# Folding the modulation sums: transposes with sums over the free dimension, or products with one column of ones

## The chip, the cores and the metric

The kernel runs on one core of one Trainium2 chip. The metric is the device time of one execution in microseconds (us). Engine names are those of the profile: PE is TensorE's matrix products, PEld its loads of stationary operands, DVE is VectorE, ACT ScalarE, POOL GpSimd, SP SyncE.

## The reference, cut to what matters

Two blocks of two layers each run on one sequence of 256 tokens with 1024 features, all in float32: latent attention, a gated convolutional feed-forward layer (FFN), block attention (MoBA), a second FFN, then a layer with windowed and forgetting attention and a recurrent (LRU) layer. Every layer is modulated by vectors that come from a conditioning vector `c`:

```
c_act = silu(c)                                   # (1, 1024)
mod   = (c_act @ mod_w[i] + mod_b[i]).reshape(B, 6, D)
hin   = x * (1 + mod[:, 1]) + mod[:, 0]           # shift and scale: one value for each feature
x     = layer_norm(ALPHA * x + mod[:, 2] * y, ...)  # gate
```

The second block does the same with `ada_w_2` (1024 by 3072 for each layer) and `ada_b_2`. So each modulation is a product of a vector with a large matrix, plus a bias. A shift or a scale is wanted as a column (128 partitions by 8: one value for each feature, with the features on the partitions); a gate is wanted as a row that is repeated on all partitions.

## The kernel before

**The products.** Weights of the layers come in chunks by SP's DMA queue into `raw`. ACT rounds each to `w_hi` (L1220), DVE takes the remainder as `w_lo` (L1777), and PE forms three products for every pair of tiles (L600 to L602 with features on the partitions, L606 to L608 with tokens there).

**The modulations.** Their matrices come by POOL's queue, 128 rows at a time, into `modraw`. DVE multiplies each piece by that piece's 128 values of `c_act` (one for each partition) and adds it to a sum of 128 by up to 2048 (`modulate`, L1806 and L1809). The eight pieces are added element by element, so each column of the sum still has to be added over the 128 partitions. That last addition is the *fold*. The sums are in 11 groups (`g` 0 to 10); each lies in one of the tiles `modsum`, `of`, `kk` or `bias`, and a fold takes it in parts of 512 columns.

**The fold, two ways.** A part of a gate (listed in `row_parts`) is multiplied by a 128 by 128 tile of ones (L693), which leaves the sum on every partition of a PSUM bank; DVE adds it to the bias row in `grow` (L1824). A part of a shift or scale is turned instead: PE transposes its four blocks of 128 by 128 into one bank (L698), so that the column's 128 values lie along the free dimension, and DVE sums each block there (L1827), giving 128 by 4 values in `modc`. When the group's last own part is done, DVE waits for its sums and adds the bias columns (L1836, a `link`: an instruction and a wait for its end).

Columns are folded for groups 1, 2, 4, 5, 6, 7 and 9, in 20 parts; group 0 has its own code (L2143 to L2158). Two parts are always folded together, so there are ten pairs:

- group 1 in the latent attention (PE's `mla_beside`, step 3), together with two gate parts;
- group 2 in the projection after it (`out_projection`), between the row units and the last three units;
- group 4 in the first FFN, at its iterations 8 and 9, and group 7 likewise in the second FFN: PE folds after the second half of the `ffn_w_in` products and before the `ffn_w_out` products of the iteration before;
- group 5 behind MoBA's eighth input chunk (its gate parts behind the seventh);
- group 6 in MoBA's output projection;
- group 9 in the forgetting attention, at steps 4 and 6 on PE.

On both engines the order of the work is the order of the code; the two sides meet by semaphores. `fold_turned` counts PE's parts, `fold_summed` those that DVE has summed. PE waits for `fold_summed` before it writes a bank again and before work that uses the same banks, as at the start of a norm (`norm_turns`) or ahead of the first row unit (`mla_beside`, `fgt_beside`).

Of the kernel before, what the change touches and what calls it, by code (L numbers as in the profile page):

```python
# [16 lines left out]
P = 128  # L17
# [25 lines left out]
ALU = mybir.AluOpType  # L43
ACT = mybir.ActivationFunctionType
AX = mybir.AxisListType
# [163 lines left out]
def build(nc, w, consts, out):  # L209
# [40 lines left out]
    with ExitStack() as ctx:  # L250
        def sb(name, shape, dt=F32):
            return ctx.enter_context(nc.sbuf_tensor(name, shape, dt))
# [3 lines left out]
        def sem(name):  # L256
            if name not in sems:
                sems[name] = ctx.enter_context(nc.semaphore(name))
            return sems[name]
# [22 lines left out]
        modc = sb("modc", [P, NG * 16])  # L282
        lncol = sb("lncol", [P, 12 * KT])
        nstat = sb("nstat", [P, 2 * 24])
        ones = sb("ones", [P, P])
# [8 lines left out]
        bank = [ctx.enter_context(nc.psum_tensor(f"bank{i}", [P, 512], F32)) for i in range(8)]  # L294


        def tiles(t, a, b):
            return t[:, a * S:b * S]
# [14 lines left out]
        def vtile(t, n, a=0, b=P):  # L313
# [15 lines left out]
        modacc = [of[:, :] if g in (3, 5, 7) else kk[:, 8 * S:12 * S] if g == 2 else bias[:, 4 * S:8 * S] if g == 10  # L329
                  else modsum[:, :] for g in range(NG)]  # L330
# [60 lines left out]
        pcol = {}  # L391
        for b, rows in enumerate(PB):
            at = b * P
# [49 lines left out]
        def row_halves(ap):  # L443
            return ap.rearrange("p (n c) -> p n c", n=2)

        def first_slot(k):
            return modraw[:, k // 2, k % 2 * D:k % 2 * D + D] if k < 4 else (vv, of)[k // 2 - 2][:, k % 2 * D:k % 2 * D + D]
# [4 lines left out]
        def of_half(ap, i):  # L452
            return ap.rearrange("p (n h c) -> p n h c", n=2, h=2)[:, :, i]
# [134 lines left out]
        def _(pe):  # L588
# [96 lines left out]
            def fold(g, b, parts=range(4)):  # L685

                pe.wait_ge(sem("mod_summed"), mod_end[g])
                for part in parts[:mod_width[g] // (4 * P)]:
                    n = fold_n[0]
                    if n >= len(b):  # L690
                        pe.wait_ge(sem("fold_summed"), n - len(b) + 1)
                    if part in row_parts.get(g, ()):
                        ins = pe.matmul(bank[b[n % len(b)]][:, :], ones[:, :], modacc[g][:, part * 512:part * 512 + 512],  # L693
                                        start=True, stop=True)
                    else:
                        for i in range(4):
                            at = (4 * part + i) * P
                            ins = pe.transpose(bank[b[n % len(b)]][:, i * P:(i + 1) * P], modacc[g][:, at:at + P], ident)  # L698
                    ins.then_inc(sem("fold_turned"), 1)
                    fold_n[0] += 1  # L700
# [7 lines left out]
            def norm_turns(n):  # L708
# [5 lines left out]
                if n in (2, 4, 5):  # L714
                    fold({2: 6, 4: 8, 5: 10}[n], (2, 3), (2, 3) if n == 2 else (0, 1))
                    fillers = 0
# [114 lines left out]
            def out_projection(name, g=None, parts=range(4)):  # L831

                u0 = unit0(name, 0)
                for kt in range(row_units[name], KT - TAIL):
                    row_unit(name, kt)
                if g is not None:
                    fold(g, (0, 1), parts)
                for kt in range(KT - TAIL, KT):
                    start_unit(u0 + kt)
                    pe.wait_ge(sem("o_ready"), heads[name][kt])  # L840
                for t, h in BLOCKS:
                    for kt in range(KT - TAIL, KT):
                        ins = row_block(u0 + kt, (o_hi, o_lo), kt, t, h, False, kt == KT - 1)
                        if (t, h) == BLOCKS[-1] and kt < KT - 1:
                            ins.then_inc(sem("w_used"), 1)
                    ins.then_inc(sem("w_used" if (t, h) == BLOCKS[-1] else "acc_done"), 1)

            def ffn(l):
                for i in range(FI + 1):
# [9 lines left out]
                    if l == 0 and i == 5:  # L859
                        fold(3, (2, 3))  # L860
# [31 lines left out]
            for m in range(KT):  # L892
                for t in range(2):
                    at = (m % 2) * S + t * P
                    ins = pe.transpose(bank[4 + m // 2][:, at:at + P], x[:, t * D + m * P:t * D + (m + 1) * P],
                                       ident)
                ins.then_inc(sem("x_turned"), 1)
            pe.wait_ge(sem("params_in"), 16 * N_PARAM)
            for b, rows in enumerate(PB):
                n = sum(r[1] for r in rows)  # L900
                ins = pe.transpose(bank[b // 4][:, (b % 4) * P:(b % 4) * P + n], prow[0:n, b * P:(b + 1) * P],
                                   cst[0:n, C_ID:C_ID + n])
# [11 lines left out]
            for j in range(2):  # L914
                for i in range(4):
                    at = (8 * j + i) * P
                    ins = pe.transpose(bank[2 + j][:, i * P:(i + 1) * P], modsum[:, at:at + P], ident)
# [15 lines left out]
            def rank_sum(j):  # L933
# [3 lines left out]
                for m in range(2):  # L937
# [18 lines left out]
                      stop=True).then_inc(sem("bias_turned"), 1)  # L956
# [12 lines left out]
            for i, at in enumerate((C_DUP, C_DUPS)):  # L969
                ins = pe.matmul(bank[4][:, i * S:(i + 1) * S], cst[0:64, at:at + P], tiles(kk, 4, 5)[0:64, :],  # L970
                                start=True, stop=True)
# [147 lines left out]
            for t in range(2):  # L1119
                ins = pe.transpose(bank[4][:, S + t * P:S + (t + 1) * P], tiles(kk, 9, 10)[:, t * P:(t + 1) * P],  # L1120
                                   ident)
# [5 lines left out]
                      skip_group_check=True)  # L1127
            pe.matmul(bank[7][:, S + P:2 * S], f_wide[:, P:2 * P], not_later, start=False, stop=True,
                      skip_group_check=True).then_inc(sem("f_summed"), 1)
# [630 lines left out]
        def _(dve):  # L1760
            nxt, mod_n, fold_n, chain = [split0], [0], [0], [0]

            def link(ins):

                chain[0] += 1
                ins.then_inc(sem("vec_step"), 1)
                dve.wait_ge(sem("vec_step"), chain[0])
# [13 lines left out]
            def product(*key):  # L1781
# [5 lines left out]
            fold_bias = {0: ("mod_b", 0, 16), 1: ("mod_b", 24, 8), 2: ("mod_b", 32, 8), 4: ("mod_b", 48, 16),  # L1787
                         5: ("mod_b", 72, 8), 6: ("mod_b", 80, 8), 7: ("ada_b", 0, 16), 9: ("ada_b", 24, 16)}
# [24 lines left out]
            def fold(g, b, parts=range(4)):  # L1813

                width = mod_width[g] // (4 * P)
                rows = row_parts.get(g, ())
                for part in parts[:width]:
                    n = fold_n[0]
                    dve.wait_ge(sem("fold_turned"), n + 1)
                    src = bank[b[n % len(b)]][:, :]  # L1820
                    if part in rows:
                        dve.wait_ge(sem("grow_in"), 16 * gate_of[g] + 16)
                        dst = grow[:, part % 2 * 512:part % 2 * 512 + 512]
                        dve.tensor_tensor(dst, src, dst, ALU.add).then_inc(sem("fold_summed"), 1)  # L1824
                    else:
                        at = 16 * g + 4 * part
                        dve.tensor_reduce(modc[:, at:at + 4], src.rearrange("p (i c) -> p i c", i=4),  # L1827
                                          AX.X, ALU.add).then_inc(sem("fold_summed"), 1)
                    fold_n[0] += 1
                own = [part for part in range(width) if part not in rows]  # L1830
                if not own or own[-1] not in parts:
                    return
                dve.wait_ge(sem("fold_summed"), fold_n[0])
                name, r, n = fold_bias[g]
                at = 16 * g + 4 * own[0]
                link(dve.tensor_tensor(modc[:, at:at + n], modc[:, at:at + n], pcol[name][:, r:r + n], ALU.add))  # L1836

            def mod8(g, half):
                return modc[:, 16 * g + 8 * half:16 * g + 8 * half + 8]
# [224 lines left out]
            def ffn(l):  # L2064
                w01 = pcol[f"conv_w{l}"]
                for i in range(FI):
# [26 lines left out]
                    if l == 1 and i == 1:  # L2093
                        fold(6, (2, 3), (2, 3))
                    if l == 0 and i == 5:
                        fold(3, (2, 3))
                    if i in (FI - 3, FI - 2):
                        fold((4, 7)[l], (2, 3), (0, 1) if i == FI - 3 else (2, 3))
# [32 lines left out]
            for k in range(KT):  # L2131
                acc, src = of_half(modsum[:, :], 0), row_halves(first_slot(k))
                dve.wait_ge(sem(f"first_in{k}"), 16)
                if k == 0:
                    ins = dve.tensor_scalar(acc, src, c_act[:, 0:1], None, ALU.mult)
                else:
                    dve.wait_ge(sem("first_summed"), k)
                    ins = dve.scalar_tensor_tensor(acc, src, c_act[:, k:k + 1], acc, ALU.mult, ALU.add)
# [16 lines left out]
            for part in (1, 3):  # L2155
                n = fold_n[0]
# [138 lines left out]
            for h in range(2):  # L2295
                for side in range(2):
                    dst = vv[:, :].rearrange("p (t n f) -> p t n f", t=2, n=12)[:, :, 2 * h + side,
                                                                               side * 64:(side + 1) * 64]
                    src = bank[4][:, S:2 * S].rearrange("p (t f) -> p t f", t=2)[:, :, h * 64:(h + 1) * 64]
# [248 lines left out]
```

## Time and profile before

| | |
|---|---|
| median of 3 runs | 887.49 us (886.9 to 888.95) |
| the profiled execution | 888.87 us; span of its instructions 887.1 us |
| PE busy | 838.9 us (95%) |
| PEld busy | 764.1 us (86%) |
| DVE busy | 720.8 us (81%) |
| ACT busy | 507.1 us (57%) |
| POOL busy | 76.5 us (9%) |
| granted TensorE clock | 0.999 of full speed |

The span runs from the first to the last instruction. PEld overlaps PE. Matrix products are pipelined and their ends are modelled, so the busy time of PE is an upper view; for how fast a group of them runs, the distance between starts is read. Busy shares are means over stages with different limits; the chain of waits, followed back from the last instruction, says which engine set the end in each stretch.

### The profile page before, as it was taken

Reading aid. Unit: us, or ns where it says so; the run is one execution under the profiler, and the core shown is the slowest. Engines: PE = TensorE matmul, PEld = TensorE weight load, DVE = VectorE, ACT = ScalarE, POOL = GpSimd, SP = SyncE. Lnnn points to the kernel's source line nnn. Section 1 sums busy time; section 2 is a strip of 40 time slices with the busy share of each in tenths; the row PEclk is TensorE's granted clock in tenths of the full one; section 3 lists DMA queues with packets and bytes.
Section 4 is the critical chain, followed back from the end, with each engine's and each line's share of the span. In section 5 each row is a group of like instructions: output and inputs, shape, how many; then the busy total and the mean of one; then the engine's idle time right before and its main releaser. Section 6 shows DMA issues by size and latency. Waiting matters only on the chain.

```text
span 887.1 us, 14810 instructions
## 1 busy us (share of the span) xinstructions
PE 838.9 (95%) x5685; PEld 764.1 (86%) x5685; DVE 720.8 (81%) x1144; ACT 507.1 (57%) x877; POOL 76.5 (9%) x121
## 2 busy tenths in 40 slices
PE   3999999999999999999999999999989899999986
PEld 3777879999999989999789999999869799879974
DVE  4778988888878878889888888777678877889896
ACT  2227657454445465458475454454475767856994
POOL 2110100010000000023000003120000000100000
PEclk9999999999999999999999999999999999999999
DMA  9998865778887758986946879988634685745531
GB/s 318 366 334 294 285 217 169 256 265 303 298 315 270 255 174 284 382 319 209 338 137 214 294 251 301 291 252 279 204 115 151 214 279 192 230 150 185 179 137 48
DMA packets 124998, 216.31 MB, mean 244 GB/s; under 512 B 12507, under 2 KB 98247, under 8 KB 118784
## 3 DMA queue, kind: packets, MB, share of 16 engines
q1 hardware_dynamic: 108156, 133.48, 44.9%
q0 software_dynamic: 13808, 73.51, 23.4%
q10 hardware_dynamic: 2964, 8.37, 2.9%
q8 instruction: 46, 0.75, 0.3%
q14 instruction: 24, 0.20, 0.1%
HBM read 214.18 MB, written 1.15 MB: 243 GB/s over the span
## 4 chain that ended last, share of the span: by engine, by line
PE 59%; DVE 19%; ACT 9%; DMA 8%; issue 4%; SPq 0%; DVEq 0%; ACTq 0%
PE bank L600 10%; PE bank L602 10%; PE bank L601 10%; PE bank L606 6%; PE bank L608 6%; PE bank L607 6%; DVE w_lo L1777 4%; DMA modraw<-in_mod_w 3%; DVE modsum L1809 3%; DMA raw<-in_moba_w_in 2%; ACT w_hi L1220 2%; DMA vv<-in_mod_w 1%; DVE prob L1870 1%; DVE kk L2405 1%; PE bank L693 1%
## 5 line engine op out<-in xcount | busy, mean ns | idle before, releaser
L1777 DVE TENSOR_TENSOR w_lo<-raw,w_hi 128x1024 fp32r<-128x1024 f32 (+1 forms) x236 | 276.1, 1205 | 58.6 <-ACT w_hi L1220 58.2
L600 PE MATMUL bank<-h_hi,w_hi 128*128 128x256 f32 x1072 | 306.0, 285 | 1.5 <-ACT w_hi L1220 0.9
L602 PE MATMUL bank<-h_hi,w_lo 128*128 128x256 f32 x1072 | 303.2, 283 | 0.0
L601 PE MATMUL bank<-h_lo,w_hi 128*128 128x256 f32 x1072 | 303.2, 283 | 0.0
L1220 ACT ACTIVATE w_hi<-raw 128x1024 fp32r<-128x1024 f32 (+1 forms) x236 | 236.8, 1037 | 62.1 <-DMA raw<-in_moba_w_in 21.1
L600 PEld LDWEIGHTS bank<-h_hi,w_hi 128*128 128x128 f32 x1072 | 205.6, 192 | 3.4 <-issue 1.3
L601 PEld LDWEIGHTS bank<-h_lo,w_hi 128*128 128x128 f32 x1072 | 205.6, 192 | 1.0 <-issue 0.2
L602 PEld LDWEIGHTS bank<-h_hi,w_lo 128*128 128x128 f32 x1072 | 205.5, 192 | 0.0
L606 PE MATMUL bank<-w_hi,o_hi 128*128 128x512 f32 x304 | 121.2, 399 | 6.6 <-issue 2.1
L608 PE MATMUL bank<-w_hi,o_lo 128*128 128x512 f32 x304 | 118.6, 390 | 0.0
L607 PE MATMUL bank<-w_lo,o_hi 128*128 128x512 f32 x304 | 118.5, 390 | 0.0
L1809 DVE SCALAR_TENSOR_TENSOR modsum<-modraw,small,modsum 128x2048 f32<-128x2048 f32 (+1 forms) x39 | 79.8, 2046 | 7.6 <-DMA modraw<-in_mod_w 5.4
L606 PEld LDWEIGHTS bank<-w_hi,o_hi 128*128 128x128 f32 x304 | 57.2, 188 | 20.0 <-issue 7.7
L608 PEld LDWEIGHTS bank<-w_hi,o_lo 128*128 128x128 f32 x304 | 57.1, 188 | 12.3
L607 PEld LDWEIGHTS bank<-w_lo,o_hi 128*128 128x128 f32 x304 | 57.2, 188 | 10.8 <-issue 0.2
L1404 ACT ACTIVATE kk<-kk 128x512 f32<-128x512 f32 x22 | 13.9, 632 | 73.7 <-DVE kk L2081 73.7
L537 POOL DMA_DIRECT2D modraw<-in_mod_w x48 | 25.6, 533 | 345.4 <-DVE modsum L1809 130.8
L537 POOL DMA_DIRECT2D modraw<-in_ada_w x32 | 17.5, 545 | 327.2 <-DVE modsum L1809 131.4
L1809 DVE SCALAR_TENSOR_TENSOR of<-modraw,small,of 128x2048 f32<-128x2048 f32 (+1 forms) x21 | 41.9, 1994 | 2.2 <-issue 0.6
L1410 ACT ACTIVATE o_hi<-kk 128x512 fp32r<-128x512 f32 x22 | 13.9, 632 | 45.1 <-DVE kk L2085 41.0
L1399 ACT ACTIVATE kk<-bank,cols 128x256 f32<-128x256 f32 x44 | 22.4, 559 | 29.8 <-PE bank L602 29.8
L2088 DVE TENSOR_TENSOR o_lo<-kk,o_hi 128x512 fp32r<-128x512 f32 x22 | 15.2, 693 | 16.7 <-ACT o_hi L1410 16.7
(328 smaller groups left out, 1247.7 us busy)
## 6 DMA issues: line engine op xcount, KB each, us to landing
raw<-in_ffn_w_in SPq DMA_DIRECT2D x88, 512.0 KB, 6.1
modraw<-in_mod_w POOLq DMA_DIRECT2D x32, 1024.0 KB, 6.7
raw<-in_ffn_w_out SPq DMA_DIRECT2D x44, 512.0 KB, 7.6
modraw<-in_ada_w POOLq DMA_DIRECT2D x16, 1024.0 KB, 5.3
raw<-in_attn_w_in SPq DMA_DIRECT2D x26, 512.0 KB, 5.1
raw<-in_moba_w_in SPq DMA_DIRECT2D x24, 512.0 KB, 9.7
modraw<-in_mod_w POOLq DMA_DIRECT2D x20, 512.0 KB, 5.0
modraw<-in_ada_w POOLq DMA_DIRECT2D x16, 512.0 KB, 5.1
```

The source lines that it names most:

```text
L537: pool.dma_start(modraw[:, half, base + at:base + at + src.shape[1]], src).then_inc(sem(mod_sem[n]), 16)
L600: pe.matmul(dst, cut(hi(u)), a_hi, start=first, stop=False, skip_group_check=True)
L601: pe.matmul(dst, cut(hi(u)), a_lo, start=False, stop=False, skip_group_check=True)
L602: return pe.matmul(dst, cut(lo(u)), a_hi, start=False, stop=last, skip_group_check=True)
L606: pe.matmul(dst, a_hi, cut(hi(u)), start=first, stop=False, skip_group_check=True)
L607: pe.matmul(dst, a_hi, cut(lo(u)), start=False, stop=False, skip_group_check=True)
L608: return pe.matmul(dst, a_lo, cut(hi(u)), start=False, stop=last, skip_group_check=True)
L1220: act.activation(hi(v), raw_unit(v), ACT.Copy).then_inc(sem("w_hi_ready"), 1)
L1399: act.activation(tiles(conv, s, s + 1), bank[0][:, t * S:(t + 1) * S], ACT.Identity, bias=cb[:, f:f + 1], scale=w2[:, 2 * FT + f:2 * FT + ...
L1777: dve.tensor_tensor(lo(v), raw_unit(v), hi(v).bitcast(F32), ALU.subtract).then_inc(sem("w_lo_ready"), 1)
L1809: ins = dve.scalar_tensor_tensor(acc, src, ck, acc, ALU.mult, ALU.add)
L2088: dve.tensor_tensor(tiles(o_lo, s, s + 2), tiles(gated, s, s + 2), tiles(o_hi, s, s + 2).bitcast(F32), ALU.subtract).then_inc(sem("ff_g_re ...
```

## The change

For the groups above 0, PE no longer transposes the blocks of a shift or scale. Each block of 128 by 128 is the stationary operand of a product whose moving operand is one column of ones, so the sum over the partitions comes out as one column of the bank; four products give the part's 128 by 4 values. DVE reads these four columns and adds the bias columns in the same instruction, into `modc`; the sum over the free dimension and the separate bias addition go. DVE's `fold` now waits for its own last instruction at the end of every call, gate parts included; before, it returned without that wait unless the call had the group's last own part. Group 0, the gate parts, all DMAs and the places of all folds stay as they are.

```diff
@@ PE, fold
+                    elif g:
+                        for i in range(4):
+                            at = (4 * part + i) * P
+                            ins = pe.matmul(bank[b[n % len(b)]][:, i:i + 1], modacc[g][:, at:at + P], ones[:, 0:1],
+                                            start=True, stop=True, skip_group_check=True)
                     else:
                         for i in range(4):
                             at = (4 * part + i) * P
@@ DVE, fold
                     else:
-                        at = 16 * g + 4 * part
-                        dve.tensor_reduce(modc[:, at:at + 4], src.rearrange("p (i c) -> p i c", i=4),
-                                          AX.X, ALU.add).then_inc(sem("fold_summed"), 1)
+                        name, r, _ = fold_bias[g]
+                        first = min(p for p in range(width) if p not in rows)
+                        at, r = 16 * g + 4 * part, r + 4 * (part - first)
+                        dve.tensor_tensor(modc[:, at:at + 4], src[:, 0:4], pcol[name][:, r:r + 4],
+                                          ALU.add).then_inc(sem("fold_summed"), 1)
                     fold_n[0] += 1
-                own = [part for part in range(width) if part not in rows]
-                if not own or own[-1] not in parts:
-                    return
                 dve.wait_ge(sem("fold_summed"), fold_n[0])
-                name, r, n = fold_bias[g]
-                at = 16 * g + 4 * own[0]
-                link(dve.tensor_tensor(modc[:, at:at + n], modc[:, at:at + n], pcol[name][:, r:r + n], ALU.add))
```

## Rows read from the trace of the kernel before

**Rows 1.** The page: busy time of each engine, its share and its instructions.
```profile
PE 838.9 (95%) x5685; PEld 764.1 (86%) x5685; DVE 720.8 (81%) x1144; ACT 507.1 (57%) x877; POOL 76.5 (9%) x121
```

**Rows 2.** A stretch of the first FFN: length, then each engine's busy time (instructions), granted clock, DMA.
```profile
270.00:300.00 30.00, 30.00 (x219) 28.41 (x218) 24.27 (x29) 13.82 (x18) 1.51 (x3) 1.00 0.87 311
```

**Rows 3.** Chain of waits, pieces at the folds: start, length, what.
```profile
93.18 0.87 PE bank L698 x8
...
120.50 1.21 DVE modc L1827 x2
...
609.50 0.87 PE bank L698 x8
...
764.13 1.28 DVE modc L1827 x2
...
767.38 1.20 DVE modc L1827 x2
```

**Rows 4.** Instructions of L698, then of L693: duration min/median/max in ns, times.
```profile
L698 PEld LDWEIGHTS bank<-cst,modsum x56: 138/140/143, 38.1 to 766.1; 128*128 128x128 f32 x56
L698 PE MATMUL bank<-cst,modsum x56: 270/272/300, 38.1 to 766.2; 128*128 128x128 f32 x56
...
L693 PEld LDWEIGHTS bank<-modsum,ones x12: 186/188/190, 91.2 to 639.0; 128*128 128x128 f32 x12
```

**Rows 5.** Weight loads in order of time: start, length, kind, count, idle before.
```profile
39.12 0.09 PEld L955 LDWEIGHTS bank<-prob,relb 33*8 33x8 f32 x2 [0.17 <-issue]
...
91.19 0.30 PEld L693 LDWEIGHTS bank<-modsum,ones 128*128 128x128 f32 x2 [0.20 <-DVE modsum L1809]
...
656.85 0.19 PEld L600 LDWEIGHTS bank<-h_hi,w_hi 128*128 128x128 f32 x1 [1.10 <-issue]
656.96 0.19 PEld L601 LDWEIGHTS bank<-h_lo,w_hi 128*128 128x128 f32 x1
657.08 0.19 PEld L602 LDWEIGHTS bank<-h_hi,w_lo 128*128 128x128 f32 x1
...
662.80 0.20 PEld L1113 LDWEIGHTS bank<-cst,prob 16*128 16x128 f32 x2
```

**Rows 6.** Weight loads by shape: busy, mean ns.
```profile
L928 PEld LDWEIGHTS bank<-kk,raw 128*64 128x64 f32 x16 | 2.0, 136 | 1.6 <-issue 0.7
```

**Rows 7.** DVE's groups by line and shape: busy, mean ns | idle before.
```profile
L1827 DVE TENSOR_REDUCE modc<-bank 128x4 f32<-128x512 f32 x20 | 12.8, 682 | 1.8 <-PE bank L698 1.8
...
L1824 DVE TENSOR_TENSOR grow<-bank,grow 128x512 f32<-128x512 f32 x12 | 7.7, 682 | 0.0
...
L1836 DVE TENSOR_TENSOR modc<-modc,cols 128x8 f32<-128x8 f32 x4 | 0.7, 168 | 0.1
...
L2145 DVE COPY lncol<-modc 128x4 f32<-128x4 f32 x2 | 0.3, 170 | 0.1
```

**Rows 8.** Order of time at group 2's fold, PE: start, length, idle before.
```profile
117.19 1.04 PE L698 MATMUL bank<-cst,kk 128*128 128x128 f32 x8
118.38 0.47 PE L606 MATMUL bank<-w_hi,o_hi 128*128 128x512 f32 x1 [0.15 <-DVE o_lo L2054]
...
126.66 1.54 PE L705 MATMUL bank<-o_hi 128*128 128x256 f32 x10
129.31 0.85 PE L705 MATMUL bank<-o_hi 128*128 128x256 f32 x5 [1.11 <-DVE prob L1870]
```

**Rows 9.** Order of time at group 9's fold, DVE.
```profile
760.19 0.29 DVE L2027 CUSTOM_DVE_ANT_0 prob<-bank,cst 128x128 f32<-128x128 f32 x1 [0.62 <-PE bank L771]
...
762.92 1.28 DVE L1809 SCALAR_TENSOR_TENSOR bias<-modraw,small,bias 128x1024 f32<-128x1024 f32 x1 [0.66 <-DMA modraw<-in_ada_w]
```

**Rows 10.** The same stretch, PE.
```profile
764.07 0.60 PE L771 MATMUL bank<-kk,qz 128*128 128x256 f32 x2
...
765.48 1.04 PE L698 MATMUL bank<-cst,modsum 128*128 128x128 f32 x8
...
768.62 0.50 PE L606 MATMUL bank<-w_hi,o_hi 128*128 128x512 f32 x1 [1.12 <-DVE modc L1827]
```

## The prediction, made before the result was known

> **What bounds the kernel now.** I read the busy times first: PE is busy 95% of the span, DVE 81%, ACT 57% [rows 1]. That alone would make PE's instructions dear and DVE's cheap, but a share is a mean over stages, so I went to the stretches. In a part of the first FFN that holds two folds, PE is busy for all 30.00 of 30 us while DVE is busy 24.27 [rows 2]. Then I followed the chain of waits and looked for the folds in it. Of the ten pairs of parts, seven lie on the chain as PE's transposes, 0.87 us each for eight of them: group 1 (93.18), both pairs of group 4, group 5, group 6, both of group 7 (the last at 609.50). Three lie on it as DVE's sums, 1.20 to 1.28 us a pair: group 2 and both pairs of group 9 [rows 3]. So the change must be priced twice: on PE at seven places, on DVE at three.
>
> **What it does on DVE.** Removed are 20 sums of 682 ns and seven bias additions of about 0.17 us; added are 20 additions of 128 by 4 [rows 7]. No row shows an addition that small out of PSUM. From below it costs 0.1 us (half of it hidden under its neighbour), from above 0.68, the duration of the 128 by 512 addition out of PSUM; I take 0.17, since an operation on 128 by 4 takes 170 ns in SBUF and one on 128 by 8 takes 168, so that below some size the elements no longer count [rows 7]. Where DVE is on the chain, a pair gives back 1.21 + 0.20 (the bias addition and its wait, about 0.03 over its 168 ns) less 0.36 (two small additions and their wait), which is 1.05 us. Behind each new wait at the end of a fold call, DVE's next piece of a modulation or of `w_lo` is queued, and PE or POOL waits for those. Eight calls get a wait that they did not have, at some 0.1 us each (the last of two adds overlaps its follower by about that). Five of these (group 3, the gate parts of 5 and 6, the first calls of 4 and 7) fall where PE has the chain, and one is priced with group 9 below; the two for the gates of groups 8 and 10 I put at nothing, and at most at 0.2.
>
> **What it does on PE.** Removed are 80 transposes. Eight of them take 0.87 us on the chain, 0.109 each [rows 3]. Added are 80 products in float32 (not the rounded form). A float32 product of this program runs in two passes, each with its own weight load: the gate parts that are folded from `modsum` are six, and they show twelve loads [rows 4]. So 80 products are 160 loads and 160 passes of one column. The moving side shrinks from 128 columns to one, but the stationary side is the same 128 by 128 block, now loaded twice, and in a slower form: 188 ns for a load as product against 140 as transpose [rows 4].
>
> What counts is how close loads can follow each other. Loads overlap in their records, so the distance of their starts is read, at places where nothing was running before. Two float32 loads of 128 columns after an idle time fill 0.30 us together; less one load's 0.188 that is 0.11 between starts. In the rounded form after an idle time, the starts 656.85, 656.96 and 657.08 are 0.11 and 0.12 apart. Two loads of eight columns fill 0.09 in all, so it is the columns that cost [rows 5]: 64 columns take 136 ns against 188 for 128, 0.81 ns a column, or 0.10 for 128 [rows 4, 6]. Two transposes with only 16 moving columns are another case: 0.20 for both less 0.14 for one, 0.06 apart [rows 4, 5]; that is the transposing load, which the new code no longer uses. I take 0.115 a pass. A pair is then 16 x 0.115 = 1.84 us in place of 0.87: 0.97 more. The bounds are 0.06 a pass (a pair 0.96, so 0.1 more) and 0.188 a pass, no overlap at all (a pair 3.01, 2.14 more). Below the 0.06 a pass might fall to almost nothing, were the load hidden; then a pair saves up to 0.87.
>
> The Trainium skill speaks of this in TensorE: Matmul & The Clock Gate, section "Back-to-back issue gap": a stream of loads and products at 128 columns is said to keep about 81 ns a product, and an isolated narrow one about 25. The starts 0.11 apart here are slower than both; whether a stream of narrow ones does better, no run here shows. FP8 and Floating Point Precision, section "TensorE Precision Notes", gives true float32 four passes; the trace has two loads a product, and by four the pair would be 32 x 0.115 = 3.68 us.
>
> **Place by place.**
> - Group 4 (two pairs), 5, 6, 7 (two pairs): PE has the chain ahead and behind, and DVE's folds have room, so each adds 0.97. In all 5.8 us.
> - Group 1 adds 0.97 to PE until group 2's fold. There, DVE comes 0.97 later but gives back 1.05. PE folds group 2 between 117.19 and the products at 118.38, which had to wait 0.15 for DVE [rows 8]; now the longer fold sets their start, near 120.1, 1.7 later. They ended near 126.66, and PE's fillers waited for DVE until 129.31 [rows 8], so about 1.9 us of cover swallow the 1.7. The two groups together: nothing, give or take 0.2.
> - Group 9: the first pair on PE delays the scores behind it by 0.97, and DVE waited for those already, 0.62 at 760.19. DVE's next stop was the landing of a modulation piece, 0.66 of waiting at 762.92 [rows 9], which takes up most of that. Then DVE is quicker by about 0.9, but meets the late scores again (764.07 plus 0.97). The second pair on PE starts at 765.48, ends 1.9 later than before (its own 0.97 and the 0.97 ahead of it), near 768.3, and DVE can end its two additions near 768.6. Before, PE went on at 768.62 [rows 10]. So both sides of this fold cancel: nothing, give or take 0.5.
>
> No DMA is moved, and SP's, POOL's and ACT's orders are untouched; transfers are released by DVE and PE and move along with them.
>
> The sum is 5.8 us: span 887.1 to 892.9, and the profiled execution's 888.87 (1.8 over its span) to 894.7. That execution lies 1.4 above the median of the runs, 887.49; on the median, 893.3 us.
>
> **The rivals.**
> 1. *Narrow products stream faster than the loads I could see* (0.06 a pass, as with the narrow transposes). For it: that row, and that no row shows this very form. Against it: the transposing load is shorter, 140 ns against 188. Six pairs at +0.1 make 0.6; group 2 gives back 0.9, group 9 about 1.2 as DVE no longer waits for PE: 1.5 faster, 886.0. At 0.08 a pass, between that row and the 0.11, a pair is 1.28, 0.41 more: 2.5 at the six, 0.6 back at group 2 and again at group 9, so 888.8. The skill's 81 ns (the section named above) would give the same.
> 2. *The product's time follows its moving columns, and the loads are hidden.* This is the way to a faster kernel: its place is the seven pairs on PE, and it decides once a pass is under 0.05 us. At 0.025, between that and the 0.01 or so by which the loads of eight columns follow each other [rows 5], a pair is 0.40: 0.47 less at six pairs, 2.8; 1.5 at groups 1 and 2; 1.7 at group 9: 881.5. Against it is that loads after an idle time, with no product in the way, still keep 0.11.
> 3. *Loads do not overlap, as each one-column product must hand over the array before the next load*, 0.188 a pass, or there are more passes. Six pairs at 2.14 are 12.8; groups 1 and 2 overrun their cover by 2.4; group 9 adds 2: 904.7.
> 4. *The sums on DVE were the true bound at all ten pairs*, so that the change gives 1.05 at each: 877. The chain has PE there, and group 5's and 6's sums waited for PE, so I give it almost nothing.
> 5. The change may hit the granted clock: thin products leave PE less to do for 2 us at a time. The clock is 1.00 in the FFN [rows 2], and no row shows such products; I count this into the third.
>
> **How the numbers follow.** The forecast, 0.10 to 0.13 a pass, has 0.70: its own range runs from 891.5 to 896. The third has 0.08. The first has 0.12, spread from 886 to 889.5, the second and fourth together 0.10. A range of 885.7 to 897.5 leaves out the second, the fourth and the third, about 0.18. About 0.2% (1.8 us) can be told from no change here: faster than 885.7 is the second and fourth with a little of the first, 0.12; from there to 889.3 is most of the first, 0.12; slower is the rest, 0.76.
>
> **What would show it.** Two weight loads for each of the 80 products, starting 0.11 to 0.12 apart, and 1.75 to 1.95 us on the chain for a pair in the FFNs; DVE's additions near 0.17 us; PE no longer waiting for DVE's sums ahead of the first `attn_o` unit; the distance from the first FFN's start to the start of its norm grown by 1.9 us, as in the second. Loads closer than 0.07, a pair under 1.2 us, or a shift in the FFNs under 1 us would make the prediction wrong, as would a gain at group 9 above 1 us.

## The result

The changed kernel takes 891.89 us (median of 6 runs, 891.31 to 895.22) against 887.39 us for the kernel before: 1.0047 times as long, 95% interval 1.0031 to 1.0063. Timed once more, in a later round, it took 893.1 us against 888.0, 1.0079 (1.0047 to 1.0111); a seventh run of that round, 946.67 us at a granted clock of 0.847, is in a slower state and left out. The ratios here and below are estimated from all the runs that are kept and are not the quotients of the medians. The kernel is slower, as forecast (893.3). Where 5.8 us were forecast, the medians give 4.5 and 5.1, the ratios 4.2 and 7.0: the timings do not tell 4.2 from 5.8, so the sizes below are read from the traces.

The busy times show the trade. This is the page of the changed kernel: its span, then busy time of each engine.

```profile
span 889.7 us, 14964 instructions
...
PE 846.5 (95%) x5765; PEld 773.0 (87%) x5765; DVE 710.1 (80%) x1137; ACT 506.5 (57%) x877; POOL 76.7 (9%) x121
```

Against [rows 1] DVE is 10.7 us less busy and PE 7.6 us more: 80 products and 80 loads more than before, since each float32 product runs in two passes. The instructions of L698, now the products (those whose sums lie in `modsum`), and of L1834, the new additions (count, duration min/median/max in ns):

```profile
L698 PEld LDWEIGHTS bank<-ones,modsum x96: 188/192/192, 91.7 to 771.1; 128*128 128x128 f32 x96
L698 PE MATMUL bank<-ones,modsum x96: 164/250/250, 92.2 to 771.1; 128*128 128x1 f32 x96
...
L1834 DVE TENSOR_TENSOR modc<-bank,cols x20: 143/154/163, 93.9 to 771.4; 128x4 f32<-128x4 f32 x20
```

Where 56 transposes stood there are 96 passes, two for each of 48 products (group 0's eight transposes stay, at another line), and a load takes 192 ns instead of 140 [rows 4]. An addition takes 154 ns instead of 682 [rows 7]. The chain of waits at the folds, to be laid beside [rows 3] (start, length, what):

```profile
92.33 1.68 PE bank L698 x16
117.35 1.68 PE bank L698 x16
276.86 1.68 PE bank L698 x16
...
610.88 1.68 PE bank L698 x16
761.76 1.68 PE bank L698 x16
769.70 1.68 PE bank L698 x16
```

All ten pairs are now on the chain as PE's work, 1.68 us each; the three places where DVE's sums stood on it are gone. The chain's share of PE rose from 59% to 69% and DVE's fell from 19% to 13%. The folds are the smaller part of that: on PE they go from 7 x 0.87 = 6.1 us of the chain to 16.8, some 1% of the span. Much of the rest comes from the stretch behind the first FFN, where the chain ran through transfers and now runs through PE (the last experiments below). An engine was relieved, and the work went to the one that already set the end.

**Where the time went.** The distance between the same two instructions in both traces tells it place by place. The marks are the starts of the gate products (L693) of the groups named, DVE's first read of a norm's input (L1870, now L1871), and MoBA's first scores on DVE. The table gives each distance less that of the first profile of the kernel before, in us:

| kernel | start to fold 1 | folds 1, 2, to norm | group 3 to end of FFN 1 (fold 4) | FFN 1 to group 5 | fold 5, to scores | MoBA, fold 6 | FFN 2 (fold 7) | group 8 to 10 (fold 9) | LRU |
|---|---|---|---|---|---|---|---|---|---|
| changed | -0.85 | -0.40 | +1.82 | -1.12 | +0.90 | -0.04 | +1.87 | +0.97 | -0.68 |
| changed, again | +0.46 | -0.43 | +1.82 | -1.11 | +0.85 | +0.73 | +1.86 | +0.91 | -0.41 |
| before, again | -0.55 | +0.01 | 0.00 | -0.27 | 0.00 | -0.06 | +0.03 | -0.46 | +0.40 |
| PE's part alone | +0.16 | +0.85 | +1.83 | -1.13 | +0.82 | +0.02 | +1.86 | +0.75 | -0.68 |
| DVE's part alone | +2.25 | -1.30 | -0.04 | -0.27 | 0.00 | -0.66 | +0.01 | -0.88 | -0.12 |
| group 2 alone | -0.19 | -1.26 | -0.04 | +0.11 | -0.01 | -0.31 | +0.03 | +0.06 | -0.13 |
| group 2 alone, again | -1.01 | -1.27 | -0.03 | +0.12 | -0.01 | -0.60 | +0.01 | -0.70 | -0.14 |
| groups 2 and 9 | +3.14 | -1.26 | -0.03 | -1.11 | +1.02 | -1.07 | +0.02 | -0.01 | +0.78 |
| delay in FFN 1 | +0.13 | -0.02 | +6.94 | -0.84 | 0.00 | -0.68 | +0.01 | -0.36 | -0.68 |
| delay in FFN 2 | -0.23 | -0.03 | -0.03 | -0.30 | 0.00 | -0.49 | +7.01 | +0.11 | -0.76 |
| 64 columns | -0.70 | -0.98 | +0.68 | -0.84 | +0.34 | -0.66 | +0.75 | -0.15 | -0.47 |
| 16 columns | +3.13 | -1.50 | -0.39 | -0.06 | -0.20 | -0.88 | -0.34 | -0.48 | -0.50 |
| 128 moving columns | -0.50 | -0.41 | +1.78 | -1.11 | +0.88 | +0.12 | +1.83 | +0.63 | -0.65 |

(Left out are two pieces: behind the second FFN, where nothing differs, and from the first norm to group 3, which is 0.12 to 0.14 longer in the six profiles whose group 2 has both products of 128 stationary columns and DVE's additions, and within 0.04 in the others. The last column ends with the span, which is known to 0.1.) The FFN columns repeat to 0.05 us over all kernels that leave them alone: there PE holds the chain, and a pair of folds can be weighed. The first and the last columns, MoBA's, and that of groups 8 to 10 scatter by half a microsecond or more in kernels that change nothing there: their transfers land differently in each execution. The two profiles of the changed kernel lie 2.6 and 4.8 us over the first of before, and much of that difference is the first column.

### The profile page after: what moved, and what is told of

Read it like the earlier page. It is cut to its first block, busy times and chain, and to the rows that moved or that the text cites. A ratio compares the mean times of both kernels' runs of the same rounds, so it can differ in the third digit from the quotient of the medians.

```text
span 889.7 us, 14964 instructions
## 1 busy us (share of the span) xinstructions
PE 846.5 (95%) x5765; PEld 773.0 (87%) x5765; DVE 710.1 (80%) x1137; ACT 506.5 (57%) x877; POOL 76.7 (9%) x121
## 4 chain that ended last, share of the span: by engine, by line
PE 69%; DVE 13%; ACT 9%; DMA 5%; issue 3%; POOL 0%; DVEq 0%; ACTq 0%; POOLq 0%
PE bank L600 11%; PE bank L602 11%; PE bank L601 11%; PE bank L606 8%; PE bank L608 7%; PE bank L607 7%; DMA modraw<-in_mod_w 4%; DVE w_lo L1782 3%; DVE modsum L1814 2%; PE bank L698 2%; ACT w_hi L1225 1%; PE bank L989 1%; DVE kk L2406 1%; PE bank L806 1%; PE bank L693 1%
```

## The experiments

**The two parts alone.** PE's products with DVE's old sums, and PE's old transposes with DVE's new additions:

```diff
# pe_part_alone: changed PE fold; DVE as before
+ dve.tensor_reduce(modc[:, at:at + 4], src.rearrange("p (i c) -> p i c", i=4), AX.X, ALU.add)
# dve_part_alone: transposes; changed DVE fold
+ dve.tensor_tensor(modc[:, at:at + 4], src[:, 0:4], pcol[name][:, r:r + 4], ALU.add)
```

> PE's products with one column as in the changed kernel, DVE's sums over the free dimension and its bias additions as before (they read the whole bank, of which only four columns are new, so the modulations are not the reference's). My theory, loads 0.105 us apart that PE pays where it has the chain: group 1 adds 0.85 and nothing comes back at group 2, the six pairs of groups 4 to 7 add 0.9 each, group 9 adds about 0.4: +6.7 us, 894. The rival, that DMA-paced stretches behind the first FFN and in MoBA take back about 1 us each of a delay ahead of them: +4.7 to +5.7, 892 to 893.

> PE's transposes as before, DVE's additions of four columns as in the changed kernel (they leave out the sum over the free dimension). My theory: 1.1 us come back at group 2 and about 1 at group 9, nothing elsewhere, since PE has the chain there: -2.1 us, 885.3. A rival, that DVE's folds bound all ten pairs: -10 us, 877. If the new waits cost DVE what the additions save: no change.

PE's part alone: 893.61 us against 889.0, 1.0066 (1.0044 to 1.0088), about +5.9 us. DVE's part alone: 886.47, 0.9975 (0.9956 to 0.9994), about -2.2 us. The first was put at +6.7 and the second at -2.1; the rival of ten DVE-bound folds (-10) falls. For the first, both my theory and its rival lie in the interval, and the trace shows some of each: the FFNs are 1.83 and 1.86 longer, but the stretch behind the first is 1.13 shorter. The change is the sum of a loss on PE and a gain on DVE that comes only where DVE had the chain.

**What a pass costs.** Three kernels change the shape of the product: half the stationary columns, sixteen of them, or 128 moving columns.

```diff
# half_columns (sixteen_columns: 16 in place of 64)
- pe.matmul(bank[b[n % len(b)]][:, i:i + 1], modacc[g][:, at:at + P], ones[:, 0:1], ...)
+ pe.matmul(bank[b[n % len(b)]][0:64, i:i + 1], modacc[g][:, at:at + 64], ones[:, 0:1], ...)
# wide_moving; DVE reads the first column of each block
+ pe.matmul(bank[b[n % len(b)]][:, i * P:(i + 1) * P], modacc[g][:, at:at + P], ones[:, :], ...)
```

> The changed kernel with stationary blocks of 128 by 64 in place of 128 by 128: each product leaves out half of its columns. My theory, that the load of the stationary columns is what a pass costs: 0.05 us a pass, a pair at 0.85 as with transposes, so only DVE's savings remain: 885.4. The rival, that a pass costs a fixed 0.105 for issue and for handing over the array: 891.9 as the changed kernel.

> The changed kernel with stationary blocks of 128 by 16: each product leaves out 112 of its 128 columns. With 128 columns a pass took 0.105 us and with 64 it took 0.064. If the load's columns go on to count (0.00064 us each), 16 columns take 0.033 a pass and a pair 0.53. If 0.064 was a floor that has nothing to do with columns, a pair stays at 1.02, and the time equals that of the half blocks.

> The changed kernel with 128 moving columns of ones in place of one. My theory: the moving columns hide the load or are hidden by it, 0.11 us a pass in place of 0.105, a pair 1.75: 892.4. The rival, that moving columns and load add up: 0.21 a pass, a pair 3.4, and about 903.

Timed: half the columns 889.23 us against 888.92, 0.9998 (0.9981 to 1.0016); sixteen columns 884.77 against 888.0, 0.9962 (0.9942 to 0.9982); 128 moving columns 892.03 against 888.92, 1.0055 (1.0035 to 1.0075). The first pair of group 4 shows it best; these are PE's instructions there in time order (start, length, line, operands, count), one fence for each kernel: before, changed, half columns, sixteen columns, 128 moving.

```profile
277.69 0.28 PE L602 MATMUL bank<-h_hi,w_lo 128*128 128x256 f32 x1
277.81 1.03 PE L698 MATMUL bank<-cst,modsum 128*128 128x128 f32 x8
278.60 0.47 PE L606 MATMUL bank<-w_hi,o_hi 128*128 128x512 f32 x1
```

```profile
276.58 0.28 PE L602 MATMUL bank<-h_hi,w_lo 128*128 128x256 f32 x1
276.70 1.84 PE L698 MATMUL bank<-ones,modsum 128*128 128x1 f32 x16
278.40 0.47 PE L606 MATMUL bank<-w_hi,o_hi 128*128 128x512 f32 x1
```

```profile
276.05 0.28 PE L602 MATMUL bank<-h_hi,w_lo 128*128 128x256 f32 x1
276.26 1.09 PE L698 MATMUL bank<-ones,modsum 128*64 128x1 f32 x16
277.28 0.50 PE L606 MATMUL bank<-w_hi,o_hi 128*128 128x512 f32 x1
```

```profile
279.34 0.28 PE L602 MATMUL bank<-h_hi,w_lo 128*128 128x256 f32 x1
279.55 0.55 PE L698 MATMUL bank<-ones,modsum 128*16 128x1 f32 x16
280.03 0.50 PE L606 MATMUL bank<-w_hi,o_hi 128*128 128x512 f32 x1
```

```profile
276.90 0.28 PE L602 MATMUL bank<-h_hi,w_lo 128*128 128x256 f32 x1
277.02 1.95 PE L698 MATMUL bank<-ones,modsum 128*128 128x128 f32 x16
278.73 0.47 PE L606 MATMUL bank<-w_hi,o_hi 128*128 128x512 f32 x1
```

From the last product ahead to the first one behind, a pair takes 0.91 us before, 1.82 changed, 1.23 with half the columns, 0.69 with sixteen, 1.83 with 128 moving columns. So 128 moving columns cost no more than one (the time is what I expected, +4.9 us): the moving side is not what is paid. The stationary columns are. These are the loads in the same place, for 128, 64 and 16 of them:

```profile
276.58 1.88 PEld L698 LDWEIGHTS bank<-ones,modsum 128*128 128x128 f32 x16
```

```profile
276.26 1.01 PEld L698 LDWEIGHTS bank<-ones,modsum 128*64 128x64 f32 x16
```

```profile
279.54 0.46 PEld L698 LDWEIGHTS bank<-ones,modsum 128*16 128x16 f32 x16
```

They start 0.112, 0.058 and 0.025 us apart (the group's length less one load's duration, 192, 138 and 93 ns, over 15). The products, read in the same way, start 0.106, 0.060 and 0.026 apart; with 128 columns that mean is low because the first two start only 0.03 apart. For 64 columns I expected 0.05 a pass, a pair at 0.85 and 2.1 us back. The pass takes 0.058, and the first narrow product starts 0.21 us after the last wide one where 0.12 is usual, so the pair takes 1.23 and the time does not change. A fixed 0.105 or a floor at 0.064 are out as well: the cost goes down with the columns all the way, to 0.025 a pass and 0.69 a pair for sixteen, where 0.033 and 0.53 were expected. (A narrower block also has fewer rows in its result; these runs do not separate the two.) Sixteen columns give the kernel that I had described as the rival of hidden loads, 0.025 a pass, and it is faster than the kernel before, by 3.4 us where that rival had 6.0; but it sums an eighth of the columns. With all 128, the loads were not hidden, under one moving column or under 128.

**Where DVE has the chain.** The change for one or two groups only:

```diff
+PROD = (2,)        # groups_2_and_9: (2, 9)
-                    elif g:
+                    elif g in PROD:
```

> The change for group 2 alone. My theory: PE's longer fold lies under the wait for DVE, DVE gives back 1.1 us: 886.3. If the cover is too short: no change, 887.4, or slower.

> The change for group 2 alone once more, for its size. My theory: -1.1 us, 0.9988 of the kernel before; the first timing had 0.9974.

> The change for groups 2 and 9 alone, where DVE has the chain. My theory: 1.1 us back at group 2, and at group 9 PE's longer folds cancel DVE's savings: 886.3. The rival, that DVE's saving at group 9 arrives whole: 884.5.

Group 2 alone took 886.2 us against 889.0, 0.9974 (0.9959 to 0.9989), and the second time 887.69 against 888.0, 0.9995 (0.9973 to 1.0017). Both traces have the same 1.26 us less at that fold, lose 0.14 and 0.13 of it before group 3, and have nothing elsewhere that the kernel before does not show too. So I take 1.1 us as the gain, as expected, and the first timing as a lucky one. It is the fastest of the kernels that compute the whole, by a margin that the timings barely resolve. With group 9 as well: 887.64 against 888.92, 0.9990 (0.9968 to 1.0012): nothing added, as my theory said, and not the 884.5 of the rival. The distance of group 9 is -0.01, where DVE's part alone has -0.88. That column scatters by as much, so I read it closer to the fold, from DVE's last `modsum` piece ahead of it (750.30 before) to its first read of `kk` behind it (777.27 before): 26.02 us in DVE's part alone, 27.07 with groups 2 and 9. In the first profile it is 26.97. So DVE's additions save 0.95 there, and PE's longer folds cost 1.05.

The fold of group 2, DVE in time order, before and then changed:

```profile
120.41 1.28 DVE L1827 TENSOR_REDUCE modc<-bank 128x4 f32<-128x512 f32 x2
121.73 0.17 DVE L1836 TENSOR_TENSOR modc<-modc,cols 128x8 f32<-128x8 f32 x1
121.93 0.17 DVE L1844 TENSOR_SCALAR lncol<-modc 128x8 f32<-128x8 f32 x1
```

```profile
118.15 2.35 DVE L1782 TENSOR_TENSOR w_lo<-raw,w_hi 128x1024 fp32r<-128x1024 f32 x2
120.42 0.22 DVE L1834 TENSOR_TENSOR modc<-bank,cols 128x4 f32<-128x4 f32 x2
120.67 0.17 DVE L1845 TENSOR_SCALAR lncol<-modc 128x8 f32<-128x8 f32 x1
```

From the first sum to the norm's coefficients took 121.93 - 120.41 = 1.52 us, and takes 0.25 now. PE's fold starts at 117.19 in both; with 16 passes the last units start at 118.89 instead of 118.38 [rows 8], 0.5 us later. PE's fillers, which waited 1.11 for DVE before [rows 8], now run through without a wait: the cover is used up.

**Does a delay in an FFN arrive at the end?**

```diff
+                    if g in (4,):      # delay_after_moba: (7,)
+                        for i in range(16):
+                            pe.transpose(bank[b[n % len(b)]][:, i % 4 * P:(i % 4 + 1) * P], ident, ident)
```

> The kernel before, with 32 idle transposes ahead of each of the two pairs of group 4's fold in the first FFN: 3.5 us of PE twice. My theory, that a delay of PE in the FFN moves everything behind it: +7.0 us, 894.4. The rival, that the DMA-paced stretch of MoBA's input takes back about 1 us: 893.4; if that stretch is paced by transfers that do not wait for PE at all, less than 892.

> The kernel before, with the same 32 idle transposes ahead of each pair of group 7's fold, in the second FFN, behind MoBA. My theory: +7.0 us, 894.4, the same as with the delay in the first FFN. The rival, that the DMA-paced stretches between the two FFNs take back part of a delay: this one is 1 us or more slower than the delay in the first FFN.

> The kernel before, unchanged, timed and profiled once more: how much its DMA-paced stretches differ from one execution to another. If the changed kernel's shorter stretch between the first FFN and MoBA's seventh chunk (1.1 us less) is only such a difference, this profile shows it shortened as well in some way; if a delay ahead of the stretch is what shortens it, the stretch stays within 0.3 us of the first profile. The time itself: no change.

> The changed kernel once more: +4.5 us against the kernel before, with the two FFNs 1.82 and 1.87 us longer again, and group 5's stretch 0.9.

Expected were +7.0 us for each delay. The delay in the first FFN gives 894.5 us against 889.0, 1.0075 (1.0051 to 1.0098); that in the second 895.13 against 888.92, 1.0076 (1.0054 to 1.0098). The kernel before, again: 888.42 against 888.0, 1.0004 (0.9982 to 1.0026), with that stretch 0.27 us shorter, inside the 0.3 that I had set. The changed kernel, again, has the 1.82, 1.86 and 0.85 that were expected. The timings cannot tell the two delays apart. The traces can: of 6.94 us in the first FFN, 0.84 come back in the stretch up to group 5; behind the delay in the second FFN nothing like that is seen. In the table, all six profiles with a longer first FFN have that stretch 0.84 to 1.13 shorter. Of the seven others six are within 0.30 of the first profile; the seventh (groups 2 and 9) has -1.11 with a first FFN of the usual length, and loses 1.02 at once behind it. What goes in the changed kernel is a wait of PE at the end of the stretch, for the last piece of group 5's sum. Before, then changed:

```profile
372.67 0.70 PE L693 MATMUL bank<-of,ones 128*128 128x512 f32 x1 [0.97 <-DVE of L1809]
```

```profile
372.26 1.96 PE L693 MATMUL bank<-of,ones 128*128 128x512 f32 x4
```

In the kernel before that stretch hangs on transfers: two on its chain take 10.69 and 11.43 us. In the changed one the chain runs through PE's products there. This explains why the size of the delay hardly matters: about as much as PE waited can come back, and no more. From the norm's first read to these products it is 52.50 us before, and 51.37 to 51.38 in all five profiles in which PE does not wait there (changed, changed again, PE's part, 128 moving columns, groups 2 and 9); the other two with a longer FFN, the delay in it and the 64 columns, still wait 0.11 and 0.10 and stand at 51.66. Why the last piece of the sum comes earlier in these profiles I did not settle. As groups 2 and 9 show, it can without a longer FFN, so that the delay is its cause is likely and not shown.

## Why the prediction was right, and where its sizes were off

- *PE pays 0.97 a pair at six pairs.* Right in kind: two loads for each product, and the stationary load sets the pace. The new pair was also right in size: 0.115 a pass and 1.84 a pair were forecast, and the loads are 0.112 apart and the pair takes 1.82 between its neighbours. What was off is the old pair: its 0.87 is the piece on the chain, and between the same neighbours it takes 0.91. So a pair costs 0.91 more and six pairs 5.5 instead of 5.8: 1.82, 0.9 and 1.87 in the columns of folds 4, 5 and 7, and for fold 6, whose column scatters, 1.93 against 1.02 between the products beside it.
- *Groups 1 and 2 cancel.* They gain 0.4 up to the norm and 0.3 up to group 3, more than the 0.2 that the step allowed. Group 1 adds 0.85 and not 0.97, and DVE gives back 1.26 (group 2 alone), where 1.05 were counted: the sums, the bias addition and the wait took 1.52 and not 1.41, and two additions and their wait take 0.25 and not 0.36. The cover under PE's longer folds holds, as the step said, but only just: PE's part alone has only group 1's +0.85 there, and PE's wait for DVE is gone.
- *Group 9 cancels.* Right against the profile that the step was read from, and in the way described. DVE waited longer for the delayed scores, which swallowed its wait for the transfer [rows 9]; on PE the wait for DVE's sums ahead of the first `attn_o` unit, 1.12 [rows 10], is gone. These are DVE's instructions in the changed kernel (last in brackets: idle time before, and what ended it):

```profile
764.24 0.29 DVE L2028 CUSTOM_DVE_ANT_0 prob<-bank,cst 128x128 f32<-128x128 f32 x1 [1.55 <-PE bank L776]
...
766.23 1.28 DVE L1814 SCALAR_TENSOR_TENSOR bias<-modraw,small,bias 128x1024 f32<-128x1024 f32 x1
767.43 0.22 DVE L1834 TENSOR_TENSOR modc<-bank,cols 128x4 f32<-128x4 f32 x2
768.85 0.29 DVE L2028 CUSTOM_DVE_ANT_0 prob<-bank,cst 128x128 f32<-128x128 f32 x1 [1.20 <-issue]
...
771.42 0.16 DVE L1834 TENSOR_TENSOR modc<-bank,cols 128x4 f32<-128x4 f32 x1 [0.44 <-PE bank L698]
```

  The wait at the scores is 1.55 instead of 0.62, that at 766.23 is gone, and the last addition waits for PE. The column's +0.97 is mostly not the fold's: DVE is 3.11 us later than before at 750.30, ahead of the fold, after a wait of 0.65 for a transfer that the first profile does not have, and 3.27 later at 777.27, behind it: 0.16 for the fold. But this is in part luck. The wait of 0.66 for a transfer that the step counted as cover [rows 9] is not there in every execution. Six profiles leave this fold alone. Between these two marks the first takes 26.97 us and group 2 alone, which waits 0.89 and 0.83 for transfers, 27.15; the other four wait for a transfer at most 0.16 and take 26.37 to 26.48. The changed kernel takes 27.13 and 27.08, so beside those four it loses 0.6 to 0.8, just past the 0.5 that the step allowed.
- *"Transfers are released by DVE and PE and move along with them."* This step is the one that failed. The stretch behind the first FFN does not move along: 1.1 us come back there, and the sum had no term for it. With it the places add up to -0.3 + 1.8 - 1.1 + 0.9 + 0.9 + 1.9 + 0.2 = 4.3, or 4.8 with 0.7 for group 9, beside the 4.5 and 5.1 of the medians.
- *The rivals.* Faster streams, hidden loads, loads without overlap and four passes are all out by the 0.112 between loads and the two passes of each product; the granted clock of the profiled execution stayed at 0.999. That DVE bounds all ten folds is out by DVE's part alone.

The narrow transposes, 0.06 apart, were the right row to worry about: by the sum of the first rival, such a pace would have made the change a gain.

## What to carry to other kernels

A sum over the partitions by a product with one column is not a small product: here PE paid for loading the whole block, twice in float32, whether one column moved or 128. Leave the sum to an engine that has room, unless that engine holds the chain at that very place; of the ten pairs here, only that of group 2 was shown to gain. (The data as the moving operand, as the gate parts have it, was not tried for these columns; it leaves the sums along the free dimension.) Price an edit at each place where it occurs, by the engine that the chain names there, and weigh it between two fixed instructions of a PE-bound stretch rather than by spans.

## What the hardware showed beside this

Narrow stationary blocks load faster, though not in proportion: loads of 128, 64 and 16 columns followed each other at 0.112, 0.058 and 0.025 us. Ahead of the narrow blocks the first load came later: 0.21 (64 columns) and 0.20 us (16) after the start of the last wide product, while the first load of the 128-column blocks started together with that product. Executions whose code is the same up to the first fold differ by up to 4.2 us there (-1.01 to +3.14 in the table), and by 0.05 in the FFNs that they leave alone, so a profile's span says less than its PE-bound stretches.
